# A new order of row tiles in the second out pass of a hybrid decoder layer

**Profile.** The page is one execution under the profiler, slowest core; times in us unless marked ns, Lnnn a source line. Parts: engine busy times, 40 slices in busy tenths (PEclk is TensorE's granted clock), DMA queues, the critical chain, the costliest instruction groups (busy, mean ns, idle before and its releaser), DMA issues.

```text
span 1269.9 us, 16023 instructions
## 1 busy us (share of the span) xinstructions
PE 1212.2 (95%) x5878; PEld 1008.4 (79%) x5878; DVE 771.8 (61%) x979; ACT 608.8 (48%) x852; POOL 621.4 (49%) x429
## 2 busy tenths in 40 slices
PE   5899999999998899999799999999999999999996
PEld 4678888888886799688678888888888888888885
DVE  3546326254278455356887866666666655756787
ACT  6344716446372666616744434434434444444433
POOL 2029777668971456212675766666666666000000
PEclk8899999999999899999999999999999999999999
DMA  9714333515631413010443543534553548868633
GB/s 314 204 34 116 100 85 99 132 50 133 168 83 34 166 25 123 19 33 2 171 144 117 166 146 114 156 120 140 156 158 93 164 163 304 287 233 293 204 133 133
DMA packets 177422, 174.91 MB, mean 138 GB/s; under 512 B 15999, under 2 KB 142284, under 8 KB 175692
## 3 DMA queue, kind: packets, MB, share of 16 engines
q1 hardware_dynamic: 176992, 173.90, 44.3%
q10 hardware_dynamic: 364, 0.14, 0.0%
HBM read 139.90 MB, written 34.12 MB: 137 GB/s over the span
## 4 chain that ended last, share of the span: by engine, by line
PE 66%; POOL 14%; issue 7%; DVE 5%; ACT 2%; DMA 1%; POOLq 0%; SPq 0%; ACTq 0%; DVEq 0%
PE ps L2852 19%; PE ps L2854 19%; PE ps L2853 19%; POOL ada_raw L1171 4%; POOL ada_raw L1174 3%; PE ps L3112 3%; POOL w_split L1154 3%; POOL ada_raw L1176 2%; DVE sub_tmp L2250 1%; DVE inv_lanes L2254 1%; POOL ada_sum L1180 1%; PE ps L3142 1%; PE ps L3247 1%; PE ps L3248 1%; PE ps L3225 1%
## 5 line engine op out<-in xcount | busy, mean ns | idle before, releaser
L2852 PE MATMUL ps<-h_p,w_units 128*128 128x512 f32 x616 | 240.8, 391 | 5.8 <-POOL w_units L1331 4.1
L2854 PE MATMUL ps<-h_p,w_units 128*128 128x512 f32 x616 | 240.4, 390 | 0.0
L2853 PE MATMUL ps<-h_p,w_units 128*128 128x512 f32 x616 | 240.3, 390 | 0.0
L2852 PE MATMUL ps<-h,w_split 128*128 128x512 f32 x448 | 179.6, 401 | 2.7 <-DVE h L2110 2.7
L2853 PE MATMUL ps<-h,w_split 128*128 128x512 f32 x448 | 177.3, 396 | 0.0
L2854 PE MATMUL ps<-h,w_split 128*128 128x512 f32 x448 | 176.9, 395 | 0.0
L1331 POOL TENSOR_TENSOR w_units<-f_units,w_units 128x512 fp32r<-128x512 f32 x88 | 121.9, 1397 | 96.4 <-ACT w_units L1878 42.9
L2852 PEld LDWEIGHTS ps<-h_p,w_units 128*128 128x128 f32 x616 | 115.9, 188 | 32.1 <-issue 6.8
L2854 PEld LDWEIGHTS ps<-h_p,w_units 128*128 128x128 f32 x616 | 116.0, 188 | 24.3
L2853 PEld LDWEIGHTS ps<-h_p,w_units 128*128 128x128 f32 x616 | 115.9, 188 | 23.8
L1878 ACT ACTIVATE w_units<-f_units 128x512 fp32r<-128x512 f32 x88 | 55.2, 628 | 152.4 <-DVE f_units L2630 87.3
(11 more groups left out here) (386 smaller groups left out, 2345.9 us busy)
## 6 DMA issues: line engine op xcount, KB each, us to landing
w_up_raw<-in_w_up_dram SPq DMA_DIRECT2D x44, 512.0 KB, 6.9
ada_raw<-in_ada_w_dram SPq DMA_DIRECT2D x32, 512.0 KB, 4.1
w_raw<-in_w_in_dram SPq DMA_DIRECT2D x28, 512.0 KB, 5.6
a_raw<-act_dram SPq DMA_DIRECT2D x25, 512.0 KB, 5.9
t_raw<-in_w_down_dram SPq DMA_DIRECT2D x22, 512.0 KB, 5.3
act_dram<-cg SPq DMA_DIRECT2D x22, 512.0 KB, 2.9
t_dram<-t_out SPq DMA_DIRECT2D x11, 1024.0 KB, 5.2
b_raw<-t_dram SPq DMA_DIRECT2D x20, 512.0 KB, 6.3
```

Source lines behind the costliest of these rows:

```text
L2852: pe.matmul(dst, a_hi, b_hi, start=(first and n == 0), stop=False, skip_group_check=onto)
L2853: pe.matmul(dst, a_hi, b_lo, start=False, stop=False, skip_group_check=onto)
L2854: mm = pe.matmul(dst, a_lo, b_hi, start=False, stop=(last and n == len(pairs) - 1), skip_group_check=onto)
```

**Old kernel.**

| what | value |
|---|---|
| median of 3 runs | 1272.0 us |
| the profiled execution, its span | 1271.7 us, 1269.9 us |
| TensorE busy over the span | 1212.2 us (95%) |
| second out pass and first weight tile | about 566 to 650 us |
| TensorE busy 600 to 610, 610 to 620 us | 8.20, 8.17 us of 10 |
| TensorE busy 620 to 630, 630 to 640 us | 7.24, 7.58 us of 10 |
| granted TensorE clock 620 to 630, 630 to 640 us | 1.00, 0.83 |

**Task.**

```python
y = jnp.concatenate([ya, yb], axis=-1) @ w_out[i]      # out projection, 1024 x 1024
x = x + gt1 * y
h = rmsnorm(x, norm2_w[i]) * (1.0 + sc2) + sh2         # norm, scale, shift
gate, up = jnp.split(causal_dwconv(h @ w_up[i], conv_ff_w[i]), 2, axis=-1)
x = x + gt2 * ((jax.nn.silu(gate) * up) @ w_down[i])
```

**Patch.** The second pass takes the tiles in strict alternation, 0, 4, 1, 5, 2, 6, 3, 7, instead of 0, 1, 4, 2, 5, 3, 6, 7. Operands 7 and 5 lie interleaved by tile in memory, so that the room of tile 7's part (`i = 3`) is free when the pass has read tile 3, at place 6; the first weight sums are kept there and are computed by GpSimd behind that point, where before they waited for the end of the pass. The lists of splits follow the new order, VectorE makes four late low parts, of tile 7 alone, where it made eight, of tiles 6 and 7; those of tile 6 move to GpSimd.

```diff
-        ROWS2 = (0, 1, 4, 2, 5, 3, 6, 7)
+        ROWS2 = (0, 4, 1, 5, 2, 6, 3, 7)
...
+        def w_sum(f, op):
+
+            return w_full(op) if f else f_p75[:, TH - 1, *{3: (0, 1), 6: (0, 0), 5: (1, 0), 7: (1, 1)}[op], :, :]
...
-        LATE_LO = [(7, 3), (6, 3), (6, 6), (7, 6), (6, 7), (7, 7), (6, 4), (7, 4)]
+        LATE_LO = [(7, 3), (7, 6), (7, 7), (7, 4)]
...
-                pool.wait_ge(s.out_mm, 4 * TT)
-                pool.tensor_tensor(w_full(5), u0, u1, ALU.add).then_inc(s.up_sum, 1)
+                pool.wait_ge(s.out_mm, 2 * TT + 2 * place(TH - 1) + 2)
+                pool.tensor_tensor(w_sum(0, 5), u0, u1, ALU.add).then_inc(s.up_sum, 1)
...
-            for tt, op in LO_ORDER[4:14]:
+            for tt, op in LO_ORDER[8:14]:
                 h_lo(tt, op)
             up_sums_first()
-            up_lo(0, 3)
-            h_lo(5, 6)
-            up_lo(0, 6)
-            up_lo(0, 5)
-            up_lo(0, 7)
-            h_lo(5, 4)
+            for tt, op in LO_ORDER[14:16]:
+                h_lo(tt, op)
+            for (tt, op), split in zip(LO_ORDER[16:], PRODUCTS_FIRST[2:]):
+                up_lo(0, split)
+                h_lo(tt, op)
             up_lo(0, 4)
...
             for n in range(1, TT):
                 norm2_square(n)
                 before = ROWS2[n - 1]
+                if n == TT - 1:
+                    norm2_scale(n)
                 if before >= TH:
                     norm2_late(before)
-                norm2_scale(n)
+                if n < TT - 1:
+                    norm2_scale(n)
                 late = [ROWS2[n - 2]] if n >= 2 and ROWS2[n - 2] >= TH else []
+                if n == TT - 1:
+                    norm2_stage(before)
+                    up_top(0, 3)
                 for tt in late:
                     for op in H_LATE[:4]:
                         h_top(tt, op)
-                if before < TH:
+                if before < TH and n < TT - 1:
                     norm2_stage(before)
...
-            late_sums(TT - 2)
             norm2_modulate(TT - 1)
-            for tt, op in LATE_LO[:2]:
-                late_h_lo(tt, op)
+            late_h_lo(TT - 1, 3)
             late_sums(TT - 1)
-            fifth_lo(TT - 2)
             fifth_lo(TT - 1)
-            for tt, op in LATE_LO[2:6]:
-                late_h_lo(tt, op)
+            late_h_lo(TT - 1, 6)
+            late_h_lo(TT - 1, 7)
```

More of the change, by code:

```diff
@@ L219, in build_program @@
         HOP = [4, 2, 4, P]
-        h_p7 = sb("h_p7", o_h, HOP, F32R)
-        h_p5 = sb("h_p5", o_h + 16 * KIB, HOP, F32R)
+        h_p75 = sb("h_p75", o_h, [4, 2, 2, 4, P], F32R)
         h_p64 = sb("h_p64", o_h + 32 * KIB, [4, 2, 2, 4, P], F32R)
@@ L225, in build_program @@
         h_p3 = sb("h_p3", o_z, HOP, F32R)
-        f_p7 = sb("f_p7", o_h, HOP)
-        f_p5 = sb("f_p5", o_h + 16 * KIB, HOP)
+        f_p75 = sb("f_p75", o_h, [4, 2, 2, 4, P])
         f_p64 = sb("f_p64", o_h + 32 * KIB, [4, 2, 2, 4, P])
@@ L621, in h_op @@
                 return h_p64[:, :, 0 if op == 6 else 1, :, :, :]
-            return {1: h_p1, 2: h_p2, 3: h_p3, 5: h_p5, 7: h_p7}[op][:, :, :, :, :]
+            if op in (7, 5):
+                return h_p75[:, :, 0 if op == 7 else 1, :, :, :]
+            return {1: h_p1, 2: h_p2, 3: h_p3}[op][:, :, :, :, :]
         def h_full(op, i):
@@ L627, in h_full @@
                 return f_p64[:, i, 0 if op == 6 else 1, 1, :, :]
-            return {1: f_p1, 2: f_p2, 3: f_p3, 5: f_p5, 7: f_p7}[op][:, i, 1, :, :]
+            if op in (7, 5):
+                return f_p75[:, i, 0 if op == 7 else 1, 1, :, :]
+            return {1: f_p1, 2: f_p2, 3: f_p3}[op][:, i, 1, :, :]
         def h_hi(op, i):
@@ L646, in build_program @@
         H_LATE = (3, 7, 6, 5, 4)
[L647 to L651, removed]
-        LATE_LO = [(7, 3), (6, 3), (6, 6), (7, 6), (6, 7), (7, 7), (6, 4), (7, 4)]
+        HI_ORDER = ([(0, 1), (0, 2)] + [(4, op) for op in H_LATE[:4]] + [(1, 1), (1, 2), (4, 4)]
+                    + [(5, op) for op in H_LATE[:4]] + [(2, 1), (2, 2), (5, 4), (3, 1), (3, 2)]
+                    + [(6, op) for op in H_LATE] + [(7, op) for op in H_LATE])
+        LO_ORDER = [(0, 1), (0, 2), (4, 7), (4, 3), (4, 6), (1, 1), (1, 2), (4, 4),
+                    (5, 7), (5, 3), (5, 6), (2, 1), (2, 2), (5, 4), (3, 1), (3, 2), (6, 7), (6, 3), (6, 6), (6, 4)]
+        LATE_LO = [(7, 3), (7, 6), (7, 7), (7, 4)]
         def place(tt):
@@ L686, in sums_done @@
         def sums_done(i, step):
[L688 to L693, removed]
+            return SUM_STEPS * i + step
         def late_lo(op):
-            return max(LATE_LO.index((tt, op)) for tt in (TT - 2, TT - 1)) + 1
+            return LATE_LO.index((TT - 1, op)) + 1
         KP = FT // 2
@@ L706, in build_program @@
         T_OF = {5: 0, 6: 1, 7: 2, 4: 3}
-        SLOT_FREED = (1, 5, 7, 2)
+        SLOT_FREED = (1, 7, 7, 2)
         SUM_STEPS = 6
@@ L1330, in up_lo @@
                 full = {1: 0, 2: 1, 4: 3}
-                pool.tensor_tensor(w_op(op)[:, 1, :, :], w_up_raw[f % 2][:, full[op], :, :] if op in full else w_full(op),
+                pool.tensor_tensor(w_op(op)[:, 1, :, :], w_up_raw[f % 2][:, full[op], :, :] if op in full else w_sum(f, op),
                                    w_op(op)[:, 0, :, :].bitcast(F32), ALU.subtract).then_inc(s.up_lo, 1)
@@ L1337, in up_sums_first @@
                 pool.wait_ge(s.up_raw_in[0], 32)
-                pool.wait_ge(s.out_mm, 4 * TT)
-                pool.tensor_tensor(w_full(5), u0, u1, ALU.add).then_inc(s.up_sum, 1)
+                pool.wait_ge(s.out_mm, 2 * TT + 2 * place(TH - 1) + 2)
+                pool.tensor_tensor(w_sum(0, 5), u0, u1, ALU.add).then_inc(s.up_sum, 1)
                 pool.wait_ge(s.up_sum, 1)
-                pool.tensor_tensor(w_full(6), w_full(5), g0, ALU.subtract).then_inc(s.up_sum, 1)
-                pool.tensor_tensor(w_full(7), g0, u0, ALU.subtract).then_inc(s.up_sum, 1)
+                pool.tensor_tensor(w_sum(0, 6), w_sum(0, 5), g0, ALU.subtract).then_inc(s.up_sum, 1)
+                pool.tensor_tensor(w_sum(0, 7), g0, u0, ALU.subtract).then_inc(s.up_sum, 1)
                 pool.wait_ge(s.up_sum, 2)
-                pool.tensor_tensor(w_full(3), g1, w_full(6), ALU.subtract).then_inc(s.up_sum, 1)
+                pool.tensor_tensor(w_sum(0, 3), g1, w_sum(0, 6), ALU.subtract).then_inc(s.up_sum, 1)
             def multiply(f):
@@ L1358, in first_lo @@
                                        ALU.subtract).then_inc(s.down_lo_first, 1)
-            for tt, op in LO_ORDER[:4]:
+            for tt, op in LO_ORDER[:8]:
                 h_lo(tt, op)
@@ L1851, in h_top @@
                     wait(s.norm_lo, norm2_low(i, 1 if op == 6 else 2))
+                if tt == TT - 1 and op in (7, 5):
+                    wait(s.up_lo, split_done(0, 6 if op == 7 else 5))
                 act.activation(h_hi(op, i), full, ACT.Copy).then_inc(s.norm_hi, 1)
@@ L1876, in up_top @@
                     wait(s.up_sum, sum_done(f, op))
+                    if f == 0:
+                        wait(s.out_mm, 4 * TT)
                 full = {1: 0, 2: 1, 4: 3}
-                act.activation(w_op(op)[:, 0, :, :], w_up_raw[f % 2][:, full[op], :, :] if op in full else w_full(op),
+                act.activation(w_op(op)[:, 0, :, :], w_up_raw[f % 2][:, full[op], :, :] if op in full else w_sum(f, op),
                                ACT.Copy).then_inc(s.up_hi, 1)
@@ L1924, in _ @@
                     up_top(0, 2)
+            up_top(0, 6)
             keep_p1(0)
@@ L1927, in _ @@
             h_top(TT - 1, 3)
[L1928 to L1931, removed]
+            up_top(0, 5)
             h_top(TT - 1, 7)
[L1933 to L1936, removed]
             up_top(0, 7)
-            h_top(TT - 1, 4)
+            for op in H_LATE[2:]:
+                h_top(TT - 1, op)
             up_top(0, 4)
@@ L2569, in late_sums @@
                 dve.wait_ge(s.norm_late, 4 * (i + 1))
+                if tt == TT - 1:
+                    dve.wait_ge(s.up_lo, split_done(0, 3))
                 dve.tensor_tensor(h_full(7, i), h11(i), first, ALU.subtract).then_inc(s.h_sum, 1)
@@ L2583, in fifth_lo @@
                 dve.wait_ge(s.norm_hi, norm2_top(tt, 5))
+                if tt == TT - 1:
+                    dve.wait_ge(s.up_lo, split_done(0, 7))
                 dve.tensor_tensor(h_op(5)[:, i, 1, :, :], second, h_hi(5, i).bitcast(F32),
@@ L2691, in _ @@
             keep_u2(0)
-            for tt, op in LATE_LO[6:]:
-                late_h_lo(tt, op)
+            late_h_lo(TT - 1, 4)
             def sum_down(m, which):
@@ L3331, in mlp_first @@
                 pe.wait_ge(s.x2_out, 4 * TT)
-                pe.wait_ge(s.norm_lo, norm2_low(5, 3))
+                pe.wait_ge(s.norm_lo, norm2_low(6, 3))
                 pe.wait_ge(s.norm_lo_late, late_lo(3))
                 product(0, 3, FIRST_BANK, False)
-                pe.wait_ge(s.norm_lo, norm2_low(5, 6))
+                pe.wait_ge(s.norm_lo, norm2_low(6, 6))
```

(3 more changed lines are left out.)

**Outcome.** About level: a run takes 0.32% more time than it did.

Over 15 runs of each kernel the median is 1276.24 us after and 1273.28 us before; the ratio is 1.0032, with a 95% interval of 1.0022 to 1.0043, so the change costs about 0.0032 x 1273.28 = 4.1 us (2.8 to 5.5). The ratio goes by the fast runs alone, without one run of the kernel before that took 3966.89 us; the two medians differ by 2.96 us, near the low end of that interval. The profiled execution after has a span of 1274.0 us, where before had 1269.9.

What follows compares the result with a forecast made beforehand. TensorE was taken to bound this stretch, losing time to idle and a lower clock. Adding 1.8 us in the pass and about 1.5 behind it gave 3 us slower, 1275 us, with 1270 to 1279 eight times in ten.

Steps and rivals of the forecast that it cites:

- TensorE idles 6.1 us: Before product 1, TensorE waits 6.1 us for tile 3: 4.3 for VectorE and ScalarE, 0.55 high part, 1.26 GpSimd's low part.
- The low clock's 1.8 us again, in product 1: After the idle before product 1, TensorE's lower granted clock costs 1.8 us there, as in the old kernel's product 3.
- the low clock of the old kernel as a cost: In the old kernel's product 3, behind its 3.65 us wait for GpSimd's weight sums, low clock cost another 1.8 us.
- product 6 at 21 us behind the pass against 19.5: Product 6 starts 21 us behind the pass instead of 19.5, tile 7's chain having no more slack than before.
- Two waits instead of one before the end of the pass, 1.8 us more: Transposes wait 1.8 us for VectorE; two such waits precede the pass's end instead of one, 1.8 us more.
- the other side: Clock holds through the idle and VectorE's shorter tile 7 list brings product 6 forward 3 us: about 1269 us; faster 0.18.

**Why the prediction was right, and where its steps were off.**

The forecast was 1275 us, 3 us slower; measured were 1276.24 us and a ratio of 1.0032, 4.1 us slower (2.8 to 5.5). The direction and the reason for it held, two steps didn't. The total came nearer than its terms did, and that is in part luck: in the profiles each term is larger than forecast and one was missing, while the timed runs show less of a difference than the profiles.

**The main cause.** In the strict alternation tile 3, which the first product of the up projection needs, is transposed only behind the last out tile. TensorE then idles 6.28 us while VectorE, ScalarE (which scales tile 7 first) and GpSimd prepare it, runs the first product at the low clock (products are numbered by operand and run in the order 1, 2, 3, 6, 5, 7, 4), and so transposes tile 7 at 54.49 us behind the first transpose of the pass instead of 47.01. What follows hangs on that transpose: with tile 3's high parts taken ahead of tile 7's scaling the wait fell to 4.61 us and the stretch from the first transpose to the last product of the first weight tile, that of operand 4, from 75.00 to 73.74 us; with the wait filled by 50 transposes that nothing reads it fell to 71.20 us. In all six kernels with the new order the product of operand 6 came 9.5 to 9.7 us behind the transpose of tile 7, each time 0.1 us behind VectorE's low part of tile 7 for it. That the order does it, and not the early weight sums, is shown by the new order with the sums put back to the end of the pass: 74.96 us, with the same 6.28 us wait.

**The sum in three parts.** From the first transpose to the last product the old kernel takes 69.15 us and the new one 75.00. The transpose of tile 7 comes 7.48 us later; from it to product 6 takes 9.51 us instead of 12.74, 3.23 us given back; from product 6 to product 4 takes 11.00 instead of 9.40 (1.60 more, low clock). 7.48 - 3.23 + 1.60 = 5.85. The 3.23 us are read from the traces and not tested alone: ahead of product 6 VectorE no longer makes two of tile 6's low parts, its sums of tile 6 lie before the transpose of tile 7, and the low part that product 6 waits for took 1.07 us instead of 1.78. In the prediction's own terms the 5.85 us are 2.05 up to the end of the pass (forecast 1.8), 2.20 from there to product 6 (forecast 1.5) and 1.60 behind it (forecast nothing).

**"TensorE idles 6.1 us"** for tile 3, added up from 4.3 us on VectorE and ScalarE, 0.55 for the high part and 1.26 for the low one: the profile shows 6.28. The sum of durations along one chain was good to 0.2 us, because nothing else held that chain up: GpSimd had ended the weight sums 1.63 us before tile 3's high part reached it.

**"The low clock's 1.8 us again, in product 1"**: right in kind and near in size. The granted clock is 0.66 in the 10 us around it, matmuls stand 0.43 us apart instead of 0.23, and keeping TensorE busy in the wait, which left the start of product 1 where it was, brought the transpose of tile 7 forward by 2.23 us. The Trainium skill's page "TensorE: Matmul & The Clock Gate" (section "Wait — 56ns, not 53.3ns?") gives 426.7 ns between starts of 512-column matmuls at the low of the two levels, 1.2 GHz, and the trace agrees, 0.43 us; for the high level it gives 215.7 ns, where the trace of the old kernel has 0.227 us (54 steps from 564.77 to 577.01 us), and the measurement decides.

**The step that failed: the low clock of the old kernel as a cost.** The prediction counted 1.8 us of low clock in the old kernel's product 3 as lost time that goes with its wait for the weight sums. With that wait filled in the old kernel, product 3 ran at full clock and product 6 still started 59.78 us behind the first transpose (59.75 unfilled): VectorE's late low parts set it, the one for product 6 ending at 636.90 us and product 6 starting at 637.00, and product 3 had only been slow where TensorE would have waited. So the wait that the change removes, 3.65 us, stood in front of another one, and an earlier product 3 would only have waited longer for VectorE while VectorE's list stayed as long. The prediction's sum did not rest on winning it back, as it went by when product 6 starts.

**The term that was missing: low clock in product 6.** The prediction put product 6 at 21 us behind the pass against 19.5, and ended there. By the same measure, from the end of the last out matmul (617.30 + 0.39 = 617.69 us here, 617.08 + 0.39 = 617.47 before), it started 639.42 - 617.69 = 21.7 us behind, held by VectorE's low part of tile 7, and then ran slow itself: the granted clock is 0.84 in that stretch, and it cost 1.60 us to product 4. In the old kernel the clock had already recovered by then. With the long wait filled, this second fall was gone too, although the 2.3 us wait right ahead of product 6 remained; why the clock held there is not shown.

**"Two waits instead of one before the end of the pass, 1.8 us more"**: both are there, 1.82 and 1.83 us, but the old kernel's second one lies at the transpose of place 6. Up to that transpose the two kernels take the same time, 619.30 - 577.25 = 42.05 and 617.53 - 575.42 = 42.11 us; alternation as such costs nothing up to there. Counting the old one behind the pass left the sum as it was.

**The way to the other side**, a clock that holds and 3 us from VectorE's shorter list, for 1269 us: the list gave 3.23 us, but even with the clock held the new order ended at 71.20 us against 69.15, with a timed ratio of 1.0010 (0.9998 to 1.0021), which the timed runs can't tell from 1. The transpose of tile 7 still came 52.26 - 47.01 = 5.25 us later, more than the list gives back.

**What stays open.** The profiles differ by 5.85 us and the timed runs by 4.1 (2.8 to 5.5). There is one profile of the old kernel, and in it the low clock falls where it costs nothing; the old kernel with its wait filled lost 1.67 us in its profile, by a shift of the slow matmuls, and nothing in its timed runs. Whether other executions of the old kernel have slow matmuls in product 6 wasn't seen, since each kernel was profiled once. That low clock falls differently from execution to execution is seen in the code ahead of the second pass, which is the same in all eight profiles: from 50 to 60 us the granted clock is 0.66 in one of them, 0.83 in five and 1.00 in two. The Trainium skill's page "TensorE: Matmul & The Clock Gate" (section "What's actually happening") says that the number of slow matmuls at the start of a kernel differs between runs of the same kernel; these traces agree. So 2.2 and 1.6 us are the price of low clock in these profiles, and the timed runs, with 2.8 to 5.5 us for the whole change, show less of it than the profiles do.

**What to carry to other kernels.**

An order of tiles is judged by when the last tile that the next stage's first product needs is ready, and not only by how evenly the engines are loaded: here the first consumer needs the early half, and the order put that half's last tile behind the whole pass. Before a removed wait is counted as a gain, look at what the next consumer waits for: the wait for the weight sums stood in front of a wait for VectorE, and the low clock behind it was hidden in the same place. And price a new idle wait of TensorE with the low clock that follows it, here 2.2 us at once and 1.6 later beside 6.28 us of idle; transposes that nothing reads brought back 3.8 us of it. They are no sure gain: in the old kernel the same fill only moved the low clock into the next product, and its stretch grew from 69.15 to 70.82 us. Last, where a view names an engine for a wait, compare the time at which that engine ended: the wait of product 6 was put down to GpSimd, whose last part for that product had ended 3.1 us earlier, and VectorE had set it.

**What the runs showed of the hardware that was not expected.**

Fifty transposes of a 128x128 identity, 5.62 us, held the granted clock at 1.00 through the first product and also through a later product that still had a wait of 2.29 us ahead of it; without them that product's first matmuls were 0.43 us apart. Twenty-eight of them in the old kernel's 3.65 us wait held it through the next product but not through the one after, which had a wait of 2.27 us ahead of it.

A sum of two tiles in SBUF took VectorE 1.81 us instead of 0.69 while GpSimd ran its own subtraction, and ended about 0.5 us behind the end of GpSimd's instruction. The Trainium skill's page "SBUF — State Buffer" (section "Who interferes with whom") says that a VectorE instruction with two SBUF inputs contends with a GpSimd instruction that reads SBUF, and calls the ports that the two share an exclusive lock; the trace agrees, with 618.73 us for GpSimd's end and 617.47 + 1.81 = 619.28 for VectorE's, 0.55 us later. The old kernel shows the same in the low part that product 6 waits for: it took VectorE 1.78 us, against 0.68 for the one before it, and ended at 636.90, 0.56 us behind a GpSimd subtraction that ended at 634.59 + 1.75 = 636.34.
